# Expert passes of a mixture-of-experts kernel: column blocks taken in pairs, with longer weight rows

## What was changed

The seven column blocks are taken in pairs, (0, 1), (2, 3), (4, 5) and (6) alone.

- A gate or up slot of a pair holds 256 rows of 1024 columns (both blocks), so a row in memory is 4 KB; a pair has four slots of each. A slot has the same 1 MB and the same 12 matmuls, three for each block and k in turn. Block 6 keeps its slots.
- In a down slot, partition p holds the neighbouring rows 2p and 2p + 1, 8 KB on end, where before it held rows p and 128 + p. So that rows of the hidden block meet them, its transposes take every second column.
- TensorE's order is g(0), g(1), scatter, u(0), u(1), spread, and then for each pair: both g, both hT of the pair before, both u, both down of the pair before. The end is hT(6), picks, down(6), as before.
- ScalarE and VectorE do the SiLUs, the high and low halves of hidden blocks, and the multiplications for both blocks of a pair one behind the other.
- The scatter's six tiles lie in banks 7, 6, 4, 5, 7, 6 (before 7, 6, 4, 5, 2, 3), and VectorE adds all six after the split of slot 5. Gate tiles are in banks 0 and 1, up tiles in 2 and 3.

```diff
+PASS_COLS = [range(f, min(f + 2, NFC)) for f in range(0, NFC, 2)]
 PASS_SLOTS = []
-for _f in range(NFC + 1):
-    if _f < NFC:
-        PASS_SLOTS += [("gate", _f, 0), ("gate", _f, 1), ("up", _f, 0), ("up", _f, 1)]
-    if _f > 0:
-        PASS_SLOTS += [("down", _f - 1, 0), ("down", _f - 1, 1)]
+for _n in range(len(PASS_COLS) + 1):
+    if _n < len(PASS_COLS):
+        PASS_SLOTS += [(_what, PASS_COLS[_n], _h) for _what in ("gate", "up") for _h in range(2 * len(PASS_COLS[_n]))]
+    if _n > 0:
+        PASS_SLOTS += [("down", range(_f, _f + 1), _h) for _f in PASS_COLS[_n - 1] for _h in range(2)]
...
-PASS_TILES += [(("scatter", _s), "d", (7, 6, 4, 5, 2, 3)[_s]) for _s in range(6)]
+        PASS_TILES += [(("scatter", _s), "d", (7, 6, 4, 5, 7, 6)[_s]) for _s in range(6)]
...
# SyncE
+                    n = FCH * len(fs)
                     if what == "down":
-                        src = w["w_moe_down"][0][at, FCH * f + 256 * h:FCH * f + 256 * h + 256, :]
+                        src = w["w_moe_down"][0][at, FCH * fs[0] + 256 * h:FCH * fs[0] + 256 * h + 256, :]\
+                            .rearrange("a (p k) n -> p (a k) n", p=P)
                     else:
-                        src = w["w_moe_" + what][0][at, 512 * h:512 * h + 512, FCH * f:FCH * f + FCH]
+                        m = P * SLOT // n
+                        src = w["w_moe_" + what][0][at, m * h:m * h + m, FCH * fs[0]:FCH * fs[0] + n]\
+                            .rearrange("a (k p) n -> p (a k) n", p=P)
...
# ScalarE, after the split of slot s, by slot s - 2
-                    if (what, h) == ("gate", 1):
-                        wait_pass_emptied(act, ("u", (f - 2) % NFC), i, back=int(f < 2))
-                        act.activation(silu_e[f % 2], pass_tile_in(act, ("g", f), i)[:, :], ACT.Silu)\
-                            .then_inc(emptied["a"], 1)
-                        if f > 0:
-                            hidden_hi(f - 1)
+                    if (what, h) == ("gate", 2 * len(fs) - 1):
+                        for f in fs:
+                            wait_pass_emptied(act, ("u", (f - 2) % NFC), i, back=int(f < 2))
+                            act.activation(silu_e[f % 2], pass_tile_in(act, ("g", f), i)[:, :], ACT.Silu)\
+                                .then_inc(emptied["a"], 1)
+                        if fs[0] > 0:
+                            for f in (fs[0] - 2, fs[0] - 1):
+                                hidden_hi(f)
...
# VectorE, after the split of slot s, and by slot s - 2
-                    if s == 3:
-                        scattered(i, (0, 1))
-                    if s == 4:
-                        scattered(i, (2, 3, 4, 5))
+                    if s == 5:
+                        scattered(i, range(6))
...
-                    if (what, h) == ("gate", 1) and f > 0:
-                        hidden_lo(f - 1)
-                    if (what, h) == ("up", 1):
-                        wait_pass_emptied(dve, ("g", f), i)
+                    if (what, h) == ("gate", 2 * len(fs) - 1) and fs[0] > 0:
+                        for f in (fs[0] - 2, fs[0] - 1):
+                            hidden_lo(f)
+                    if (what, h) == ("up", 2 * len(fs) - 1):
+                        for f in fs:
+                            wait_pass_emptied(dve, ("g", f), i)
...
-                        if f == 2:
+                        if fs[0] == 2:
                             slots(pick, sel_of, i + 1, pick_ready)
...
# TensorE
-                        turn_over(ps[:, P * n:P * n + P], hid_e[f % 2][:, P * n:P * n + P], P, filled if n == 3 else None)
+                        rows = hid_e[f % 2][:, 256 * (n // 2):256 * (n // 2) + 256].rearrange("p (c k) -> p k c", k=2)
+                        turn_over(ps[:, P * n:P * n + P], rows[:, n % 2, :], P, filled if n == 3 else None)
...
-                for f in range(NFC):
-                    products("g", f)
-                    if f == 0:
+                for n, fs in enumerate(PASS_COLS):
+                    products("g", fs)
+                    if n == 0:
                         scatter(i)
                     else:
-                        hidden_transposed(f - 1)
-                    products("u", f)
+                        for f in PASS_COLS[n - 1]:
+                            hidden_transposed(f)
+                    products("u", fs)
...
                     else:
-                        down(f - 1)
+                        for f in PASS_COLS[n - 1]:
+                            down(f)
```

More of the change, by code:

```diff
@@ L220, in split_limits @@
     return limits
-PASS_TILES = [(("g", 0), "a", 0)]
-PASS_TILES += [(("scatter", _s), "d", (7, 6, 4, 5, 2, 3)[_s]) for _s in range(6)]
[L228 to L231, removed]
+PASS_TILES = []
+for _n, _fs in enumerate(PASS_COLS):
+    PASS_TILES += [(("g", _f), "a", _f % 2) for _f in _fs]
+    if _n == 0:
+        PASS_TILES += [(("scatter", _s), "d", (7, 6, 4, 5, 7, 6)[_s]) for _s in range(6)]
+    else:
+        PASS_TILES += [(("hT", _f), "d", 6 + _f % 2) for _f in PASS_COLS[_n - 1]]
+    PASS_TILES += [(("u", _f), "d", 2 + _f % 2) for _f in _fs]
+    if _n == 0:
+        PASS_TILES += [(("spread",), "d", 7)]
 PASS_TILES += [(("hT", NFC - 1), "d", 6 + (NFC - 1) % 2), (("picked", 0), "a", 2), (("picked", 1), "d", 3)]
@@ L582, in expert_weights @@
             def expert_weights(e, earlier):
-                for s, (what, f, h) in enumerate(PASS_SLOTS):
+                for s, (what, fs, h) in enumerate(PASS_SLOTS):
                     i = s % RING
@@ L938, in hidden_hi @@
                     g = (f - 2) % NFC
-                    act.wait_ge(used, i * PER_PASS + (n_split + PASS_SLOTS.index(("down", g, 1)) + 1
+                    act.wait_ge(used, i * PER_PASS + (n_split + PASS_SLOTS.index(("down", range(g, g + 1), 1)) + 1
                                                       - (PER_PASS if f < 2 else 0)))
@@ L942, in hidden_hi @@
                                    .rearrange("p (f s) -> p f s", f=4), ACT.Copy).then_inc(hidT_hi_ready, 1)
-                for s, (what, f, h) in enumerate(PASS_SLOTS):
+                for s in range(PER_PASS):
                     weights_hi(s)
@@ L951, in one_pass @@
                         continue
-                    what, f, h = PASS_SLOTS[s - 2]
-                    if (what, h) == ("gate", 1):
-                        wait_pass_emptied(act, ("u", (f - 2) % NFC), i, back=int(f < 2))
-                        act.activation(silu_e[f % 2], pass_tile_in(act, ("g", f), i)[:, :], ACT.Silu)\
-                            .then_inc(emptied["a"], 1)
-                        if f > 0:
-                            hidden_hi(f - 1)
-                    if (what, f, h) == ("up", 0, 1):
+                    what, fs, h = PASS_SLOTS[s - 2]
+                    if (what, h) == ("gate", 2 * len(fs) - 1):
[6 more added lines that the diff above has]
+                                hidden_hi(f)
+                    if (what, fs[0], h) == ("up", 0, 3):
                         act.activation(spread[:, 0:T], pass_tile_in(act, ("spread",), i)[:, 0:T], ACT.Sign)\
@@ L1558, in one_pass @@
                         slots(pickg, gate_of, i, pickg_ready)
-                    if s == 3:
-                        scattered(i, (0, 1))
-                    if s == 4:
-                        scattered(i, (2, 3, 4, 5))
+                    if s == 5:
+                        scattered(i, range(6))
                     if s < 2:
                         continue
-                    what, f, h = PASS_SLOTS[s - 2]
-                    if (what, h) == ("gate", 1) and f > 0:
-                        hidden_lo(f - 1)
-                    if (what, h) == ("up", 1):
-                        wait_pass_emptied(dve, ("g", f), i)
-                        wait_pass_emptied(dve, ("hT", (f - 2) % NFC), i, back=int(f < 2))
-                        tt(hid_e[f % 2], silu_e[f % 2], pass_tile_in(dve, ("u", f), i)[:, :], ALU.mult)\
-                            .then_inc(emptied["d"], 1)
-                        if f == 0:
+                    what, fs, h = PASS_SLOTS[s - 2]
+                    if (what, h) == ("gate", 2 * len(fs) - 1) and fs[0] > 0:
[4 more added lines that the diff above has]
+                            wait_pass_emptied(dve, ("g", f), i)
+                            wait_pass_emptied(dve, ("hT", (f - 2) % NFC), i, back=int(f < 2))
+                            tt(hid_e[f % 2], silu_e[f % 2], pass_tile_in(dve, ("u", f), i)[:, :], ALU.mult)\
+                                .then_inc(emptied["d"], 1)
+                        if fs[0] == 0:
                             dve.wait_ge(spread_ready, i + 1)
@@ L1991, in claim_in_pass, with split_slot @@
                 return bank[b]
-            def split_slot(what, f, h, i):
-                s = PASS_SLOTS.index((what, f, h))
+            def split_slot(what, fs, h, i):
+                s = PASS_SLOTS.index((what, fs, h))
                 pe.wait_ge(w_lo_ready, i * PER_PASS + (n_split + s + 1))
```

(20 more changed lines are left out.)

4 lines of the change are left out of this document (1 added, 3 removed).

## The computation

```python
def moe_swiglu(x, w_router, b_router, wg, wu, wd):
    logits = x @ w_router + b_router
    top_val, top_idx = lax.top_k(logits, 2)
    top_w = softmax(top_val)
    gates = einsum('blk,blke->ble', top_w, one_hot(top_idx, 8))
    out = zeros(x.shape)
    for e in range(8):
        out = out + gates[..., e:e+1] * ((silu(x @ wg[e]) * (x @ wu[e])) @ wd[e])
    return out
# wg, wu: (8, 1024, 3584)    wd: (8, 3584, 1024)
```

## Where the time went without the edit

| | before |
|---|---|
| median of three runs | 1713.34 us |
| the profiled execution | 1714.72 us, of which the span from first to last instruction is 1713.0 us |
| TensorE (PE) busy | 1641.1 us, 96% of the span |
| weight loads of TensorE (PEld) | 1398.7 us, 82% |
| VectorE (DVE) busy | 1357.7 us, 79% |
| ScalarE (ACT) busy | 1001.2 us, 58% |
| moved by DMA | 441.84 MB, mean 258 GB/s |

### Profiler output for the unedited kernel

How to read it: one execution, slowest core, us unless ns; L and a number is a source line. 1 busy time by engine, 2 the same in 40 slices (tenths; PEclk the granted TensorE clock), 3 DMA queues, 4 the chain that set the end, 5 groups by cost and what they waited for, 6 DMA issues and landing times.

```text
span 1713.0 us, 25673 instructions
## 1 busy us (share of the span) xinstructions
PE 1641.1 (96%) x9611; PEld 1398.7 (82%) x9611; DVE 1357.7 (79%) x1480; ACT 1001.2 (58%) x923; POOL 59.1 (3%) x84
## 2 busy tenths in 40 slices
PE   7999999999999998999999999999999999999993
PEld 3878889998899797888888888888888888888883
DVE  5836656767676676988988988998988988989985
ACT  1222544443445236777777777777777777777771
POOL 2002000000000202000000000000000000000002
PEclk9999999999999999999999999999999999999997
DMA  6444245555354326999999999998998998998980
GB/s 160 128 135 123 91 143 165 180 160 173 108 158 155 82 74 220 321 376 336 348 376 326 354 373 329 347 376 329 353 371 314 371 368 313 375 372 309 370 331 25
DMA packets 209696, 441.84 MB, mean 258 GB/s; under 512 B 22896, under 2 KB 26912, under 8 KB 209614
## 3 DMA queue, kind: packets, MB, share of 16 engines
q1 hardware_dynamic: 205518, 435.18, 72.4%
q0 software_dynamic: 2048, 4.29, 1.4%
q10 hardware_dynamic: 2064, 1.45, 0.4%
HBM read 437.06 MB, written 1.93 MB: 256 GB/s over the span
## 4 chain that ended last, share of the span: by engine, by line
PE 80%; DVE 10%; issue 4%; ACT 2%; DMA 2%; SPq 1%; POOL 1%; DVEq 0%; ACTq 0%; POOLq 0%
PE bank L1642 77%; PE bank L1645 3%; DVE w_lo L991 2%; DVE piece_lo L991 2%; DVE ssm L991 2%; ACT piece_hi L735 1%; ACT y_hi L925 1%; DMA r_all<-in_b_glu_dram 1%; DMA piece<-in_w_proj_a_dram 1%; DVE r_all L991 0%; DVE wide L1405 0%; DVE ssm L1439 0%; DMA piece<-in_w_ffn_gate_dram 0%; DVE y_lo L1529 0%; DVE scr L991 0%
## 5 line engine op out<-in xcount | busy, mean ns | idle before, releaser
L991 DVE TENSOR_TENSOR w_lo<-weights,w_hi 128x2048 fp32r<-128x2048 f32 x336 | 765.1, 2289 | 98.6 <-ACT w_hi L934 94.7
L934 ACT ACTIVATE w_hi<-weights 128x2048 fp32r<-128x2048 f32 x336 | 644.4, 1920 | 191.3 <-PE bank L1642 191.2
L1642 PE MATMUL bank<-w_hi,xg_hi 128*128 128x512 f32 x896 | 357.4, 399 | 6.5 <-DVE xg_lo L991 5.0
L1642 PE MATMUL bank<-w_hi,xg_lo 128*128 128x512 f32 x896 | 350.6, 391 | 0.0
L1642 PE MATMUL bank<-w_lo,xg_hi 128*128 128x512 f32 x896 | 349.8, 390 | 0.0
L991 DVE TENSOR_TENSOR piece_lo<-piece,piece_hi 128x1024 fp32r<-128x1024 f32 x126 | 150.8, 1221 | 107.5 <-ACT piece_hi L735 104.3
L735 ACT ACTIVATE piece_hi<-piece 128x1024 fp32r<-128x1024 f32 x126 | 129.5, 1054 | 146.5 <-PE bank L1642 111.7
L1642 PEld LDWEIGHTS bank<-w_hi,xg_hi 128*128 128x128 f32 x896 | 168.6, 188 | 45.7 <-issue 6.9
L1642 PEld LDWEIGHTS bank<-w_hi,xg_lo 128*128 128x128 f32 x896 | 168.5, 188 | 36.9
L1642 PEld LDWEIGHTS bank<-w_lo,xg_hi 128*128 128x128 f32 x896 | 168.9, 189 | 32.9
L1642 PE MATMUL bank<-w_hi,hidT_hi 128*128 128x512 f32 x448 | 175.0, 391 | 0.0
(11 more groups left out here) (315 smaller groups left out, 2156.2 us busy)
## 6 DMA issues: line engine op xcount, KB each, us to landing
weights<-in_w_moe_gate_dram SPq DMA_DIRECT2D x112, 1024.0 KB, 7.3
weights<-in_w_moe_up_dram SPq DMA_DIRECT2D x112, 1024.0 KB, 7.3
weights<-in_w_moe_down_dram SPq DMA_DIRECT2D x112, 1024.0 KB, 6.8
piece<-in_w_in_dram SPq DMA_DIRECT2D x48, 512.0 KB, 3.8
piece<-in_w_ffn_gate_dram SPq DMA_DIRECT2D x22, 512.0 KB, 4.6
piece<-in_w_ffn_up_dram SPq DMA_DIRECT2D x22, 512.0 KB, 4.4
piece<-in_w_ffn_down_dram SPq DMA_DIRECT2D x22, 512.0 KB, 3.9
piece<-in_w_out_dram SPq DMA_DIRECT2D x16, 512.0 KB, 4.4
```

What stands on the lines that cost most here:

```text
L934: act.activation(w_hi[s % PAIRS][:, :], ring_slot[:, :], ACT.Copy).then_inc(w_hi_ready, 1)
L991: return dve.tensor_tensor(out, a, b, op)
L1642: signals(pe.matmul(out, lhsT, rhs, start=start, stop=stop, skip_group_check=True), signal)
```

## A guess before measuring

The prediction took TensorE as the bound, not the transfers. Losses of 1.5 + 0.7 + 0.6 less 0.5 us saved made 2.3 us a pass, 17 us in all: 1730 us, 1.0% slower, range 1716 to 1746.

## Timing with the edit

New time over old: 1.014, so slower.

The changed kernel takes 1736.22 us (median of 4 runs, 1731.15 to 1737.15) against 1712.07 us for the kernel before in the same measurement (median of 4). The ratio is 1.014, with an interval of 1.0121 to 1.0158: slower by 1.4%. The forecast was 1730 us, within 1716 to 1746. The profiled execution took 1736.66 us, of which the span is 1734.9 us, against 1714.7 and 1713.0 us before. The span grew by 21.9 us, where the sum had 17.

What follows compares the result with a forecast made beforehand.

Steps and rivals of the forecast that it cites:

- the sum: All terms added: 2.3 us lost a pass, 18.4 us in eight, less 1.5 us for the first: 17 us.
- The rival of 1667 us: Transfers are the bound after all, so longer gate and up rows save 47 us: 1667 us, chance 0.04.
- Third slot: Pass start: without the scatter as cover, TensorE waits 1.40 us for slot 2's split; loss 1.5 us, first pass spared.
- Scatter: Fifth and sixth tiles wait for VectorE's adds behind slot 5's split: 0.45 and 0.1 us, with restart 0.7 us.
- Selection behind two multiplications: Second pair: VectorE's extra multiplication before the next selection delays the next split 0.5 us, with restart 0.6 us.
- The slots that should have a margin left: Splits after paired SiLUs, first and third pairs: margins of some 0.3, 0.5 and 0.2 us, so no cost.
- Savings: Bank wait at the spread gone (0.2 us), three fewer places behind transposes (0.27 us): 0.5 us a pass won.
- The step in the stationary operand: Hidden block loaded for transposes from every second word: no cost, upper end 31 us; rival that it costs, chance 0.06.
- half of a costly step: Half the upper-end cost of every-second-word loads for the transposes: 1745 us, within a rival of chance 0.06.
- The fall of the clock at the borders: Clock falls at each of seven pass borders, 11 us more: 1741 us, chance 0.03.
- Only the savings: VectorE reaches slot 2's split over 1.4 us earlier, new waits vanish, 4 us won: 1709 us, chance 0.05.
- no change: Only the third slot waits and savings are twice as large: 0.5 us a pass, around 1716 us, chance 0.10.

Runs made afterwards that it cites:

- e7: Changed kernel with each slot loaded by two 512 KB transfers, so rows are 2 KB for gate and up, 4 KB for down: 1732.99 us, ratio 1.012.
- e1: Changed kernel with VectorE's low half of the output and selection moved from behind slot 1's split to behind slot 3's: 1741.1 us, ratio 1.0161.
- e9: Changed kernel with the scatter back between two slots, after the second gate slot, in six banks, its adds after slots 3 to 6: 1721.25 us, ratio 1.0045.
- e2: Changed kernel with VectorE's six scatter adds spread behind the splits of slots 4 to 8: 1727.47 us, ratio 1.0077.
- e3: Changed kernel with VectorE's selection for the next pass moved behind the split of slot 21: 1729.64 us, ratio 1.0093.
- e6: Changed kernel with the old down-slot rows (4 KB) and the hidden block loaded for its transposes in consecutive words: 1732.25 us, ratio 1.0115.
- e5: Changed kernel with all three VectorE reorderings (e1, e2, e3) plus old down rows and consecutive-word loads (e6): 1708.75 us, ratio 0.9981.
- e4: Changed kernel with the three VectorE reorderings of e1, e2 and e3 together: 1711.88 us, ratio 0.9993.

## Looking back

### Why the prediction was right, and where terms were wrong

**The bound.** TensorE, fed in order, was the bound, and the sign followed from that. The transfers were not: the queue went on waiting for VectorE, and e7 changed the packets without changing the pass. The rival of 1667 us is out.

**Third slot.** Forecast 1.4 us of wait and 0.11 of restart; measured 1.42 and 0.11, in seven passes, none in the first. e1 and e9 take it away by two ways.

**Scatter.** Forecast 0.7 us; measured 0.80 (0.56 + 0.03 + 0.10 + 0.11), and 0.79 in e2.

**Selection behind two multiplications.** Forecast 0.6 us; measured 0.59, and 0.59 in e3. The slots that should have a margin left (SiLUs, the first and the third pair) show no wait.

**Savings: the smaller of two mis-sized terms.** Forecast 0.5 us. The three transposes of the spread and the wait behind them took 0.68 us (1070.55 to 1071.23) and take 0.46 (1091.85 to 1092.31): 0.22 won. Three restarts behind transposes went (0.27). But the sum took it that eight transposes in one place take as long as twice four, and the grouping costs 0.2 us (e6), so that little of the 0.27 is left. The second slot of a pass, which the sum did not have, waits 0.09 us less: 1067.18 to 1067.55 is 0.37 us, where 1059.03 to 1059.49 was 0.46. Together 0.4 us. In the first pass the waits at the spread and the second slot did not exist before, so there it is 0.1 us.

**The step in the stationary operand: the larger one.** It was taken as nothing, from a load of consecutive words of 139 ns. The load takes 209 ns, and 0.27 us of a pass is on the path: 2.2 us. The bound of 31 us was far too high, since a load runs beside the transpose before it. The Trainium skill (SBUF — State Buffer, The DMA port swizzle) has two hits in a line of 16 bytes as full speed; here two hits in a line make a load half as long again, so for this operand the measurement decides against the page.

**The rest of the difference.** The sum gave a span of 1730.0 us (1713.0 + 17) and it was 1734.9, 4.9 us more. In the seven later passes the terms come to 1.53 + 0.80 + 0.59 - 0.4 = 2.5 us, where the sum had 2.3, and with the step to 2.8, against 2.77 measured: 3.3 us of the 4.9 lie there. The first pass grew by 2.6 us where the sum had 0.8: about 0.3 us is the step, 0.4 the savings, 0.1 the scatter, and some 1.1 the clock. These windows show the clock at its start, before and after (columns of the earlier trace rows):

```profile
677.00:686.00 9.00, 7.09 (x24) 5.72 (x25) 8.65 (x11) 6.31 (x6) 0.00 (x0) 0.81 0.69 233
677.00:686.00 9.00, 7.17 (x19) 5.65 (x20) 7.98 (x10) 5.35 (x5) 0.00 (x0) 0.62 0.70 233
```

The first pass began at the level of 1.2 GHz both times, with matmuls 0.43 us apart, but with eight such steps before (678.91 to 682.40) and 13 after (678.84 to 684.54). Whether the change does that isn't settled. Counted from the first matmul of the pass, in one profiled execution each, there were 12 or 13 such steps in e1, e2, e3, e4, e6 and e7, but eight in e5 and seven in e9. The forecast counted no such change. Step, savings and clock all fell on the side of the loss, so the time lies above 1730 us. It stays within the range, but the upper end of the range was made for other terms (margins of up to 1.2 us a pass, half of a costly step, falls of the clock), of which little came.

**The other rivals.** The fall of the clock at the borders did not come in the changed kernel, but it came in e1 at a wait only 0.4 us longer; the chance of 0.03 was small for a case so near. "Only the savings" and "no change" needed VectorE to be early or the margins larger; both are out.

### What to carry to other kernels

A block that stands between two stages of the bottleneck engine may be the cover for the other engines' work at that place: before it is moved, list what each in-order engine has queued there, and move that work along. When a stock is only a few buffers deep, taking one wait away can pass it on whole to the next instruction of the same queue (e1: 1.3 us won at one place, as much lost at the next, and a fallen clock besides), so the edits on one queue are worth trying together (e4: all three gone). Longer rows win nothing where the transfers land before they are wanted, however busy the DMA engines look.

### What the hardware did that was not expected

- A stationary operand read from every second 32-bit word took 209 ns to load against 141 ns for consecutive words; behind running transposes only 0.01 us of each was exposed.
- About 1 us after a wait of 1.86 us, in a stream of matmuls whose other waits were 0.5 us at most, the granted clock fell to 1.2 GHz for eight matmuls in three of eight passes (e1, one execution); after the waits of 1.42 us of the changed kernel it did not.
